# Output-projection boundary through DMA transposes with the first convolution taps in halves, and a reordered opening, in an eight-core hybrid decoder trunk

## What was changed

At the `wo` boundary tiles 6 and 7 are transposed by DMA too. Blocks up0 and up1 are computed in column parts of 512, 256, 128 and 128, and block up2 starts with its first 512 columns ahead of tile 7. For that, ScalarE and VectorE do the taps of up0 in two halves, which frees its first banks sooner, and up2 has another place in the ring (exchanged with up5), so that its load doesn't wait for `wo`'s weights. The ring loads behind the boundary are held until tile 7's transpose has landed.

In the opening the pre-norm weights come as one row of 4 KB, spread over partitions by two matmuls with a row of ones and copied from PSUM to GPRE. x's tiles 4 and 5 are issued once tile 1 has landed, tile 6 once tile 2 has, tile 7 once tile 3 has; the rotary tables are issued once the first weight block has landed instead of the second; and ScalarE's squares and copies have another order.

```diff
+    GROW = place(88, [128 + D], F32)
@@
+        room = {"up2": 28 * 1024, "up5": 16 * 1024}.get(name, top)
@@
         def by_dma(s, sub, t):
-            return sub == "m" and s > 0 or sub == "f" and t < 6
+            return sub == "m" and s > 0 or sub == "f"
@@ TensorE, up
+                def take_halves(j, gv):
+                    b = banks.g % 8
+                    first, second = list(banks.freed[b]), list(banks.freed[b + 1])
+                    bank, free = banks.take(("up", s, j, gv), up_dve, (s, j, gv), 2)
+                    return b, first, second
@@
                 b00, b01 = take(0, 0), take(0, 1)
+                banks.freed[b00], banks.freed[b01] = [(up_dve, (s, 0, 0, "a"))], [(up_dve, (s, 0, 1, "a"))]
...
-                transposes(s, "f", 6, b11 + 1)
                 ht_ready(s, "f", 4)
                 ht_ready(s, "f", 5)
-                part(b00, 0, 0, 512, 768)
-                part(b01, 0, 1, 512, 768)
-                transposes(s, "f", 7, b10 + 1)
+                for b, j, gv in ((b00, 0, 0), (b01, 0, 1), (b10, 1, 0), (b11, 1, 1)):
+                    part(b, j, gv, 512, 768)
                 ht_ready(s, "f", 6)
-                part(b00, 0, 0, 768, 896)
-                part(b01, 0, 1, 768, 896)
+                for b, j, gv in ((b00, 0, 0), (b01, 0, 1), (b10, 1, 0), (b11, 1, 1)):
+                    part(b, j, gv, 768, 896)
+                block_ready(s, "up2")
+                b20, first, second20 = take_halves(2, 0)
+                freed(first)
+                part(b20, 2, 0, 0, 512)
                 ht_ready(s, "f", 7)
                 part(b00, 0, 0, 896, 1024)
                 part(b01, 0, 1, 896, 1024)
-                part(b10, 1, 0, 512, 1024)
-                part(b11, 1, 1, 512, 1024)
-                for j in range(2, NFF):
+                b21, first, second21 = take_halves(2, 1)
+                freed(first)
+                part(b21, 2, 1, 0, 512)
+                part(b10, 1, 0, 896, 1024)
+                part(b11, 1, 1, 896, 1024)
+                freed(second20)
+                part(b20, 2, 0, 512, 1024)
+                freed(second21)
+                part(b21, 2, 1, 512, 1024)
+                for j in range(3, NFF):
@@ TensorE, opening
+            pe.wait_ge(row_dve, "one")
+            pe.wait_ge(row_in, "row")
+            for h in range(2):
+                t = pe.e.matmul(PS[:, 2 + h, :], lhsT=GROW[0:1, 0:128], rhs=GROW[0:1, 128 + h * 512:640 + h * 512], start=True, stop=True)
+            t.then_inc(row_mm.h, row_mm.inc("row"))
@@ ScalarE, up
+                for gv, col in ((0, PV_FGW), (1, PV_FVW)):
+                    act.wait_ge(up_mm, (s, 0, gv, "a"))
+                    act.e.activation(out=ACC[0][gv][:, 0:512], in_=pair(("up", s, 0, gv))[:, 0:512], func=AF.Copy, ...)
...
+                        lo = 514 if j == 0 else 0
@@ VectorE, up: block 0 as tap 1 and tap 0 on columns 0 to 511 of gate and value, then on 512 to 1023
+                    dve.e.memset(acc[:, 512:514], 0.0)...
+                    dve.e.scalar_tensor_tensor(out=acc[:, 1:513], in0=u[:, 0:512], ..., in1=acc[:, 1:513], ...)
+                    dve.e.scalar_tensor_tensor(out=acc[:, 2:514], in0=u[:, 0:512], ..., in1=acc[:, 2:514], ...)
...
@@ VectorE, opening
+            dve.wait_ge(row_mm, "row")
+            dve.e.tensor_copy(out=GPRE[:], in_=PS[:, 2:4, :].rearrange("p a b -> p (a b)")).then_inc(row_dve.h, row_dve.inc("gain"))
@@ GpSimd
             root_x((0, "m", 2))
+            load(1)
             root_x((0, "m", 3))
-            load(1)
@@
                 boundary_f(s)
+                pool.wait_ge(ht_in[1], (s, "f", 7))
                 load_after(block_no[(s, "wo1")])
@@ SyncE
             x_load(0, 0)
+            sp.e.dma_start(out=GROW[0:1, 128:128 + D], in_=gbc_d[0, 0, 0:1, :]).then_inc(row_in.h, row_in.inc("row", 16))
             sp.e.dma_start(out=CST[:, 0:C_DM], in_=cst_d[:, 0:C_DM]).then_inc(id_in.h, id_in.inc("id", 16))
-            sp.e.dma_start(out=GPRE[:], in_=gbc_d[0, 0]).then_inc(gpre_in.h, gpre_in.inc((0, "m"), 16))
-            for t in range(1, 8):
+            for t in range(1, 4):
                 x_load(0, t)
-            sp.wait_ge(ring_in[1], 1)
+            sp.wait_ge(x_in[1], 0)
+            x_load(0, 4)
+            x_load(0, 5)
+            sp.wait_ge(x_in[2], 0)
+            x_load(0, 6)
+            sp.wait_ge(x_in[3], 0)
+            x_load(0, 7)
+            sp.wait_ge(ring_in[0], 0)
             rope(0, 0)
@@
-                for t in range(6):
+                for t in range(8):
                     turned(s, "f", t)
-                sp.wait_ge(pre_dve, (s, "f", 7, "hn"))
+                sp.wait_ge(ht_in[1], (s, "f", 7))
                 gains(s + 1, "m")
```

More of the change, by code:

```diff
@@ L348, in build @@
             top = 0
-        lies.append((top, top + size))
-        over.append(max([turn_of[j] for j in range(i) if lies[j][0] < top + size and lies[j][1] > top], default=-1))
+        room = {"up2": 28 * 1024, "up5": 16 * 1024}.get(name, top)
+        lies.append((room, room + size))
+        over.append(max([turn_of[j] for j in range(i) if lies[j][0] < room + size and lies[j][1] > room], default=-1))
         top += size
@@ L362, in build @@
     with nc.cleanup_on_exit():
+        row_in, row_dve, row_mm = Sem(nc, "row_in"), Sem(nc, "row_dve"), Sem(nc, "row_mm")
         cst_in, id_in, pv_in, wd_in = Sem(nc, "cst_in"), Sem(nc, "id_in"), Sem(nc, "pv_in"), Sem(nc, "wd_in")
@@ L390, in build @@
                 cst_dve, pre_dve, qk_dve, ret_dve, sc_dve, cf_dve, ln_dve, mrg_dve, post_dve, up_dve,
-                pre_pool, post_pool, ret_pool, up_pool, sc_pool, *art_in, *ln_in]
+                pre_pool, post_pool, ret_pool, up_pool, sc_pool, *art_in, *ln_in, row_in, row_dve, row_mm]
         banks = Banks((cst_in, "none"))
@@ L429, in freed, with transposes @@
                     pe.wait_ge(*f)
-            def transposes(s, sub, t, spare=None):
+            def transposes(s, sub, t):
                 k = (s, sub, t)
-                if spare is not None:
-                    banks.at[("tr",) + k] = spare
-                elif s == 0 and sub == "m":
+                if s == 0 and sub == "m":
                     freed(banks.fixed(("tr",) + k, (6, 7, 0, 1, 6, 7, 6, 7)[t], pre_act, k + ("ht",))[1])
@@ L699, in take @@
                     return b
+                def take_halves(j, gv):
+                    b = banks.g % 8
+                    first, second = list(banks.freed[b]), list(banks.freed[b + 1])
+                    bank, free = banks.take(("up", s, j, gv), up_dve, (s, j, gv), 2)
+                    assert bank == b
+                    return b, first, second
                 def part(b, j, gv, lo, hi):
@@ L705, in part @@
                                         rhs=HT[:, kc, lo:hi], start=kc == 0, stop=kc == 7)
+                    if j == 0 and hi == 512:
+                        u.then_inc(up_mm.h, up_mm.inc((s, 0, gv, "a")))
                     if hi == 1024:
@@ L956, in boundary_f @@
                 square_x((s, "f", 7))
-                evict((s, "f", 6))
-                evict((s, "f", 7))
             def up(s):
                 l, hf = s % 2, s // 2
+                for gv, col in ((0, PV_FGW), (1, PV_FVW)):
+                    act.wait_ge(up_mm, (s, 0, gv, "a"))
+                    act.e.activation(out=ACC[0][gv][:, 0:512], in_=pair(("up", s, 0, gv))[:, 0:512], func=AF.Copy,
+                                     scale=PV[:, l, col + 2:col + 3]).then_inc(up_act.h, up_act.inc((s, 0, gv, "a")))
                 for j in range(NFF):
@@ L967, in up @@
                         c = col + j * 3 + 2
-                        a = act.e.activation(out=ACC[j % 2][gv], in_=pair(("up",) + key), func=AF.Copy, scale=PV[:, l, c:c + 1])
+                        lo = 514 if j == 0 else 0
+                        a = act.e.activation(out=ACC[j % 2][gv][:, lo:1024], in_=pair(("up",) + key)[:, lo:1024], func=AF.Copy,
+                                             scale=PV[:, l, c:c + 1])
                         if hf == 0:
@@ L992, in scalar_prog @@
             square_x((0, "m", 2))
[L993 to L996, removed]
+            evict((0, "m", 0))
+            square_x((0, "m", 3))
+            evict((0, "m", 1))
+            evict((0, "m", 2))
+            square_x((0, "m", 4))
+            evict((0, "m", 3))
+            square_x((0, "m", 5))
+            square_x((0, "m", 6))
             evict((0, "m", 4))
@@ L999, in scalar_prog @@
             evict((0, "m", 5))
+            square_x((0, "m", 7))
             evict((0, "m", 6))
@@ L1039, in pre @@
                 dve.wait_ge(pre_pool, k)
-                dve.wait_ge(gpre_in, (s, sub))
+                if (s, sub) == (0, "m"):
+                    dve.wait_ge(row_dve, "gain")
+                else:
+                    dve.wait_ge(gpre_in, (s, sub))
                 if by_dma(s, sub, t - 2):
@@ L1365, in up @@
                     dve.wait_ge(up_dve, (s, "halo"))
```

(31 more changed lines are left out.)

## The computation

```python
def reference(x, ...):
    for l in range(DEPTH):
        h = rmsnorm(x, norm_mix_pre[l])
        proj = h @ w_in[l].astype(dt)
        # ... rotary retention, short gated convolution, Conformer convolution, merged by gates
        x = x + rmsnorm(merged @ w_o[l].astype(dt), norm_mix_post[l])

        h = rmsnorm(x, norm_ffn_pre[l])
        up = causal_dwconv(h @ w_up[l].astype(dt), ffn_conv_w[l])      # 3 taps per channel
        gate, val = jnp.split(up, 2, axis=-1)
        f = (jax.nn.silu(gate) * val) @ w_down[l].astype(dt)
        x = x + rmsnorm(f, norm_ffn_post[l])
    return x
```

## The kernel as it stood

| | |
|---|---|
| median of 3 runs | 2118.28 us (2117.37 to 2118.89) |
| profiled execution, its own time | 2118.3 us |
| its span on the slowest core | 2116.8 us |
| spans of the eight cores | 2109.4 to 2116.8 us |
| PE busy | 2065.6 us, 98% |
| DVE / ACT / POOL busy | 1296.8 / 797.8 / 535.4 us |
| granted TensorE clock, slowest core | 0.998 |

### One profiled run, no edit

How to read it: one execution, slowest core, us unless ns; L and a number is a source line. 1 busy time by engine, 2 the same in 40 slices (tenths; PEclk the granted TensorE clock), 3 DMA queues, 4 the chain that set the end, 5 groups by cost and what they waited for, 6 DMA issues and landing times.

```text
span 2116.8 us, 31495 instructions; the slowest of 8 cores (2109.4 to 2116.8 us)
## 1 busy us (share of the span) xinstructions
PE 2065.6 (98%) x10738; PEld 956.6 (45%) x10932; DVE 1296.8 (61%) x1869; ACT 797.8 (38%) x1257; POOL 535.4 (25%) x661
## 2 busy tenths in 40 slices
PE   6999999999999999999999999999999999999998
PEld 3444444444444444444444444444444444444443
DVE  3766457773576547776456644787647574488752
ACT  3263235442236224544224522444322552254421
POOL 1121024441112104443211210444311120044320
PEclk9999999999999999999999999999999999999999
DMA  9776737441276863843567586374315768456201
GB/s 191 158 141 112 134 73 144 74 77 41 72 138 118 140 124 70 151 79 70 144 146 132 111 142 115 75 135 76 70 25 126 127 119 148 87 99 107 50 21 60
DMA packets 124508, 223.42 MB, mean 106 GB/s; under 512 B 75840, under 2 KB 75968, under 8 KB 117696
## 3 DMA queue, kind: packets, MB, share of 16 engines
q0 software_dynamic: 31104, 148.91, 40.8%
q1 hardware_dynamic: 75840, 68.29, 12.6%
q10 hardware_dynamic: 17408, 4.20, 1.6%
HBM read 336.64 MB, written 12.65 MB: 165 GB/s over the span
## 4 chain that ended last, share of the span: by engine, by line
PE 92%; DVE 3%; DMA 2%; issue 2%; ACT 1%; POOL 0%; SPq 0%; DVEq 0%; ACTq 0%; POOLq 0%
PE PS L704 26%; PE PS L661 16%; PE PS L756 14%; PE PS L674 8%; PE PS L626 8%; PE PS L517 5%; PE PS L476 5%; PE PS L689 4%; PE PS L494 3%; PE PS L457 2%; DMA arena<-rope 1%; DVE arena L1045 1%; DVE arena L1025 1%; DMA X<-x 1%; DMA RING<-wst 0%
## 5 line engine op out<-in xcount | busy, mean ns | idle before, releaser
L704 PE MATMUL PS<-HT,RING 128*128 128x512 bf16 (+2 forms) x2884 | 608.3, 370 | 7.3 <-ACT HT L800 1.5
L704 PEld LDWEIGHTS PS<-HT,RING 128*128 128x128 bf16 x2944 | 281.7, 98 | 330.9 <-issue 8.6
L661 PE MATMUL PS<-HT,RING 128*128 128x512 bf16 x1504 | 359.8, 379 | 1.7
L756 PE MATMUL PS<-arena 128*128 128x512 bf16 x1372 | 301.3, 379 | 1.5
L1538 POOL TENSOR_TENSOR arena<-arena 128x1024 bf16<-128x1024 f32 x88 | 207.1, 2353 | 353.6 <-DVE arena L1375 176.4
L968 ACT ACTIVATE arena<-PS,PVt 128x1024 f32<-128x1024 f32 x176 | 195.1, 1113 | 264.4 <-PE PS L704 264.4
L1372 DVE SCALAR_TENSOR_TENSOR arena<-PS,PVt,arena 128x1023 f32<-128x1023 f32 x176 | 225.7, 1282 | 103.1 <-ACT FH L970 63.5
L1336 DVE SCALAR_TENSOR_TENSOR arena<-arena,PS 128x512 f32<-128x512 f32 x192 | 132.0, 688 | 244.7 <-PE PS L674 239.3
L948 ACT ACTIVATE arena<-PS 128x512 f32<-128x512 f32 x192 | 114.0, 597 | 359.9 <-PE PS L661 353.9
L1428 POOL DMA_DIRECT2D RING<-wst x172 | 98.7, 576 | 567.2 <-PE PS L674 430.7
L1375 DVE SCALAR_TENSOR_TENSOR arena<-PS,PVt,arena 128x1022 f32<-128x1022 f32 x176 | 225.6, 1282 | 19.8 <-DVE arena L1372 1.8
(11 more groups left out here) (98 smaller groups left out, 1876.9 us busy)
## 6 DMA issues: line engine op xcount, KB each, us to landing
RING<-wst POOLq DMA_DIRECT2D x104, 512.0 KB, 6.1
RING<-wst POOLq DMA_DIRECT2D x32, 1152.0 KB, 10.5
arena<-wst POOLq DMA_DIRECT2D x44, 512.0 KB, 12.8
RING<-wst POOLq DMA_DIRECT2D x20, 1024.0 KB, 7.7
arena<-glu SPq DMA_DIRECT2D x64, 263.0 KB, 5.3
RING<-wst POOLq DMA_DIRECT2D x16, 768.0 KB, 11.6
X<-x SPq DMA_DIRECT2D x16, 512.0 KB, 6.6
out<-arena SPq DMA_DIRECT2D x16, 512.0 KB, 2.8
```

What stands on the lines that cost most here:

```text
L661: t = pe.e.matmul(PS[:, b, :], lhsT=Wg[:, kc, br * 128:(br + 1) * 128], rhs=HT[:, kc, sl], start=kc == 0, stop=kc == 7)
L704: u = pe.e.matmul(PS[:, b + lo // 512, lo % 512:lo % 512 + hi - lo], lhsT=W[:, kc, gv * 128:(gv + 1) * 128], rhs=HT[:, kc, lo:hi], start=k ...
L756: y = pe.e.matmul(PS[:, b + h, :], lhsT=ACTT[:, kc, t * 128:(t + 1) * 128], rhs=WD[:, kc, h * 512:(h + 1) * 512], start=kc == 0, stop=kc = ...
```

## Expected

The prediction took TensorE, busy 98% of the span, as the bound. Boundary 6.4 us (1.6 at each of four) plus opening 4 us sum to 10.4 us, giving 2108 us, range 2103 to 2114.

## Timing with the edit

About level: a run takes 0.18% more time than it did.

The changed kernel takes 2123.02 us (median) against 2118.20 us before. The ratio is 1.0018, with a 95% interval of 1.001 to 1.0026, so it is slower by about 3.8 us. The profiled execution after took 2122.15 us.

What follows compares the result with a forecast made beforehand.

Steps and rivals of the forecast that it cites:

- TensorE bounds the kernel, so the change can win only idle time and extra work there.: Whole kernel: TensorE is busy 98% of the span; only its idling or extra work at the two changed places can be won.
- At the boundary, 17 us of blocks up0 and up1 become 15.3, so 1.6 us are won at each of four boundaries, 6.4 in all.: Boundary, up0 and up1: 17.05 us become 15.3 as 16 transposes and four short waits go; 1.6 us each, 6.4 in all.
- VectorE's chain: Boundary: up1's taps come behind ScalarE's silu of up0, so up3 may wait some 0.3 us for their banks.
- Held loads landing after they are wanted, 3 us at each boundary: Boundary, after up3 and up4 are wanted: about 3 us each; 2124 us if the opening wins nothing; slower kernel's chance 0.04.
- The forecast delay of 4 us: Boundary: held ring loads and gains, issued together after tile 7, go out some 4 us later than before.
- A DMA transpose lands in 2.8 us.: Boundary: at 2.8 us, tile 6 should be there about when its part begins; tile 7 is covered by the started up2.
- The opening gives 4 us.: Opening: tile 3 comes some 4 us sooner, earlier tables shorten the rotary wait, part returns as waits; 4 us taken.
- a wait for weight blocks: Opening: DMA queues are full throughout, so part of the gain returns as waits for weight blocks; no separate size given.

## Looking back

### Why the prediction was wrong

The prediction was 2108 us and faster; the kernel takes 2123 us and is 0.18% slower (interval 0.10% to 0.26%). The main cause is at the boundary behind the output projection. The weight loads for the next blocks were held until the last tile's DMA transpose had landed, and two gain loads of 512 KB each went out just ahead of them. So block up3, the first of the held ones, came up to 26.4 us after the first up matmul, where TensorE could use it at 22.9 to 24.4, by boundary. On the slowest core at the first boundary up3 was issued 15.7 us after the first up matmul (9.5 in the kernel before) and took 10.7 us to landing (6.9 with the gain loads behind it). On that core two boundaries cost 8.8 us of waiting, of which VectorE's taps would have asked some 2.4 in any case, and behind these waits block up3 took 8.02 and 8.16 us in place of 6.72; the granted clock behind the first wait was 0.61 over 3.5 us. The boundary change alone was 7.2 us slower than the kernel before (ratio 1.0034). With only the two gain loads moved behind blocks up3 and up4 the loss was gone, and no gain came in its place (0.9999, interval 0.9990 to 1.0008). The whole change with the gain loads moved took 2114.3 to 2115.6 us in seven of eight executions (and 2140.3 in one), which is what the opening alone took, 2114.9.

- **TensorE bounds the kernel, so the change can win only idle time and extra work there.** Right, and it cuts both ways: the kernel has one chain through TensorE, and a load that lands after TensorE wants it costs that core at least the difference. The time is that of the slowest of eight cores. After the change the best core took 2107.8 us, with no wait for a weight load anywhere, and the worst 2120.6.

- **At the boundary, 17 us of blocks up0 and up1 become 15.3, so 1.6 us are won at each of four boundaries, 6.4 in all.** The failed step. Summed over the four boundaries, the slowest core lost 8.0 us. The step's first flaw is the size even where nothing comes late. At the second boundary a core whose loads were in time started all of up0, up1 and up2 in one run:

```profile
834.04 21.50 PE L712 MATMUL PS<-HT,RING 128*128 128x512 bf16 x160
856.81 13.54 PE L712 MATMUL PS<-HT,RING 128*128 128x512 bf16 x62 [1.27 <-DVE arena L1440]
```

  160 matmuls without a wait, and then 1.27 us for VectorE's taps, which have to free the banks of up1 before up3 can start. From the first up matmul to block up4 it took 29.67 us, and 30.86 before: 1.2 us won. TensorE got faster by about 2.5 us, and VectorE's chain, which the prediction put at 0.3 us of waiting, took 1.27 back. In the other three boundaries the best cores won 0.4, 0.1 and 0.6 us, with waits of up to 1.5 us for the taps and up to 1.1 us for the transposed tiles. With the 1.2 that is 2.3 us, a third of the 6.4.

- **Held loads landing after they are wanted, 3 us at each boundary: named only as the strongest way to a slower time.** This is what happened, at two or three of the four boundaries on five of the eight cores, and it should have been the main case. The prediction gave it nothing in its sum and a chance of 0.04 to a slower kernel. Against the kernel before, the slowest core lost 3.8, 3.7 and 0.6 us at the first, second and fourth boundary and won 0.1 at the third. The numbers needed were in the trace before. There six weight loads and the two gain loads, issued together, landed 6.6 to 24.2 us after their issue, which makes some 3 us of the shared engines for each of the eight (an estimate). Issued 4 us later than before, at 333.7, and behind both gain loads, up3 would land at about 346 by this estimate (6.6 us and twice 3); 15.3 us for up0 and up1 and 7 for up2 after 321.0 end at 343. In the changed kernel it was issued at 333.91 and landed at 344.6, and TensorE was ready for it at 342.0. The forecast delay of 4 us holds counted from the start of the kernel (333.91 against 329.72 for the first load of the group). Counted from the first up matmul, which came 2.8 us sooner than before, it is 6.9 us, and that is the time that counts.

- **A DMA transpose lands in 2.8 us.** Nearly right, and only because of the hold: with it, the last tile's transpose on the slowest core landed 4.5 us after its issue at the first and the fourth boundary and 2.8 at the two others. With the hold taken out, the last tile's transpose was issued among five weight loads and took 20.1 us, landing 0.5 us after the last of them. The kernel took 2160 us, and it stayed at 2160.6 and 2161.7 us when the gain loads were moved behind as well. So the loss can't be undone by issuing the loads sooner: as long as this boundary ends with a DMA transpose, its weight loads have to stand back for it. The Trainium skill, DMA: Bandwidth & Descriptors, section Rules for kernel authors, says of safety that "A transpose next to ordinary DMAs needs nothing". The trace shows what it can cost in time, 20.1 us in place of 2.8.

- **The clock.** The prediction had no term for it. On the slowest core, at the first boundary, the mean granted clock was 0.61 over the 3.5 us behind a wait of 4.03 us, mostly at 1.2 GHz, and block up3 took 8.02 us in place of 6.72. The Trainium skill, TensorE: Matmul & The Clock Gate, section HAM oscillation — how this bites in real kernels, tells the same of a matmul loop that waits for DMA: the tile behind the wait starts at half rate. The trace agrees for this wait, by those 1.3 us. It isn't so behind every wait. Over the eight cores and four boundaries TensorE began up3 within 0.3 us of its landing, and so waited for it, 16 times; 11 times block up3 then took 8.02 to 8.41 us, and five times 6.72, the latter behind waits of 1.5 to 2.6 us and the former behind waits of 2.0 to 4.8. What decides between them is not shown.

- **The opening gives 4 us.** The size is right: the opening alone, with the boundary of the kernel before, gave 3.6 us (ratio 0.9983, interval 0.9973 to 0.9993). Of the mechanism, half was right, so part of this is luck. Tile 3 landed sooner (12.8 us in place of 17.7 on the slowest cores) and the first projection started 2.86 us sooner. The rotary tables landed before they were wanted, and the score stage's wait of 2.95 us went. What came back was not a wait for weight blocks, as the prediction had it, but one of 2.63 us for tile 7, whose load was held and which ScalarE squared late in its new order; on some cores the 40 projection matmuls behind that took 10.32 us instead of 8.80. Summed over the first stretch, the slowest core reached its first output projection 3.16 us sooner. The average core gained little of this: with the opening alone the mean over the eight cores at that point was 0.5 us sooner, and the latest core 2.8. The change evened the cores out, and the latest of them sets the time.

Open: in the fourth stage the weight loads went out 4.2 to 5.5 us later after the first up matmul than in the third, which made up3 late by the hold alone. 2.5 us of that is a fixed delay on every core between the landing of the transpose and the first load, and the profile shows nothing that held GpSimd. In the kernel before they were later there too, up3's by 3.1 us, so the change didn't bring this. A boundary with the taps in halves but with tiles 6 and 7 still transposed on TensorE, and so without a hold, was not tried.

### What to carry to other kernels

When a change makes an engine finish sooner, or holds back a stream of loads, write down for the first loads behind it when each is issued (counted from the start of the work that will use it), what goes out ahead of it on any queue, and when it is now wanted. Two loads of 512 KB that nothing reads for another 150 us cost 7 us here, by standing in front of loads that were already held back. Take landing times from loads in the same place of the queue, not from the median of a line. On several cores judge such a margin by the latest core: the same load landed 22.3 us after the first up matmul on one core and 26.4 on another.

### What the runs showed of the hardware that was not expected

- A DMA transpose from SBUF to SBUF of one 128 x 1024 bf16 tile landed in 2.7 to 5.4 us with the weight loads held back (the last tile, four boundaries, eight cores) and in 20.1 us when it was issued among five weight loads of 512 KB each; the last load landed 0.5 us before it.
- Two 512 KB loads on SyncE's queue, issued 0.5 and 0.1 us ahead of the weight loads on GpSimd's queue, landed in 4.3 and 6.9 us, and in 11.5 and 16.3 us when issued behind the first of them.
- One TensorE wait of 4.03 us for a load was followed by 3.5 us at a mean granted clock of 0.61. One of 1.97 us on another core was followed by 3.5 us at 0.68, and one of 1.96 us on a third by a full clock.
- The cores went in pairs, 0 and 1, 2 and 3, 4 and 5, 6 and 7. With the boundary change alone, in each of the five executions behind its ratio, one core of every pair ended at 2107.1 to 2110.0 us and the other at 2115.3 to 2125.2. With the whole change the two cores of a pair ended 3.1 to 13.3 us apart. In its profiled execution the core of the pair that started the first `up` later had up3 land later too (22.3 and 26.1, 23.1 and 25.7, 24.9 and 26.2, 24.4 and 26.4 us after that start). What ties the two cores together no run here shows.
